# A fused decoder-layer step: the low split of the latent queries moved from GpSimd to VectorE, with one semaphore per gathered page

## Chip, cores and metric

The kernel runs on the 8 cores of one Trainium2 chip. Each core has TensorE (PE), VectorE (DVE), ScalarE (ACT), GpSimd (POOL) and SyncE (SP), each with a program of its own that it follows in order, and 16 DMA engines. The engines meet only at semaphores. The metric is the device time in microseconds of the slowest core. Every core runs the same program on other tokens; no core waits for another.

## What is computed

One layer of a hybrid decoder for two groups of requests that share weights: a prompt of 256 tokens and 8 sequences that each decode 8 tokens behind 1024 cached positions.

```
z = rmsnorm(x) @ w_in            # queries | kv latent | rope key | pooling | 2 gates
# decoding: latent attention over the cache, read through a page table (8 pages of 128)
q_lat = einsum('thd,rhd->thr', q_nope, w_uk)
s = (einsum('thr,lr->htl', q_lat, c_all) + einsum('thr,lr->htl', q_rope, kr_all)) * scale
o = einsum('thr,rhd->thd', softmax(mask(s)) @ c_all, w_uv)
merged = sigmoid(gA) * (o @ w_attn_out) + sigmoid(gB) * (pool_mix(u) @ w_pool_out)
x = x + merged @ w_o
x = x + conv_glu(rmsnorm(x))     # w_up (2048 x 11264), causal conv of 3, w_down
y = rmsnorm(x)
```

Everything is float32. D_MODEL is 2048, there are 16 heads, the latent has 512 columns, the rope key 64, D_FF is 5632. Each core holds one decoding sequence (8 tokens) and 32 prompt tokens with 2 tokens of halo, 42 tokens in all.

## The kernel before

**Slabs.** All weights stream through each core in 250 slabs of 128 x 2048 floats (1 MB) in an order written out by hand (`ORDER`, `STREAM`). The part that matters here: slabs 0 to 12 are the kv latent, the rope queries and the rope key; 13 to 20 the first eight of `q_nope`; then `uk` 0 (slab 21), `q_nope` 8 to 11, `uk` 1 (26), `q_nope` 12 to 15, `uk` 2 (31), `pool` 0 to 3, `uk` 3 (36), `pool` 4 to 7, `gate_a`, the group map, `gate_b`, `pool_out`, `uv`, `attn_out`, `w_o`, 88 slabs of `up` and 44 of `down`. SyncE issues the slab loads into a ring of eight buffers; the load of slab g waits until slab g - 8 was used (`slab_used`).

**The split.** A float32 product is made of faster products of rounded parts. For each slab ScalarE writes the rounded high part `w_hi` (three buffers), VectorE subtracts it from the slab to get `w_lo` in place of the slab, and TensorE multiplies both. The activations are split in the same way: for the latent queries ScalarE copies `qn32` to the high half of `qn_s` (`qh_done`), and another engine subtracts to get the low half (`ql_done`). `latent_queries` waits for `ql_done` before it touches a `uk` slab.

**One loop per engine.** Each of ScalarE, VectorE and TensorE runs over the slabs g = 0 to 251 and does, at each g, first the slab's own work and then whatever the tables put there: `evacuate` (ScalarE, PSUM to `z_sb`), `transposed` (TensorE, the list `TR`), and two slabs after each transpose its `take` (VectorE) or `take_page` (ScalarE). Transposes use two PSUM banks in turn; `bank_free` makes each wait until the transpose two places before it in `TR` was taken.

**GpSimd** has a program of its own: squares, copies, and then, once the rope key slab was used, sixteen indirect DMAs (L403 and L405) that gather eight pages of the cache (`c_pages`) and eight of the rope cache (`kr_pages`), whose buffers lie where earlier operands lay. Behind them in its order come the four subtractions of the query split (L411), then the pooling branch, the gates and the convolution. Before the change all eight gathers of a kind count on one semaphore, and every page transpose waits for all of them:

```python
if name == "page":
    pe.wait_ge(c_page_in, 16 * NPG)
```

The attention of the decoding tokens (`cached_scores`, from slab 41 on) needs all transposed pages.

Of the kernel before, what the change touches and what calls it, by code (L numbers as in the profile page):

```python
# [22 lines left out]
ALU = mybir.AluOpType  # L23
# [62 lines left out]
_k = AT["uk", 0]  # L86
for _n, _g in enumerate((1, 3, 4, 7, 8, 9, 12, 13)):
    TR.append((_k + _g, "page", _n))
for _n, _g in enumerate((14, 17)):
    TR.append((_k + _g, "kr_page", _n))  # L90
# [53 lines left out]
def program(nc, slabs, x_all, x_tok_in, vecs, consts, masks, g_kv, g_final, rows_in, pages_in, cache, cache_rope,  # L144
# [15 lines left out]
    with ExitStack() as ctx:  # L160
        def sem(name):
            return ctx.enter_context(nc.semaphore(name))
# [147 lines left out]
        x1_in, chist_in = sem("x1_in"), sem("chist_in")  # L310
        c_page_in, kr_page_in = sem("c_page_in"), sem("kr_page_in")
        raw_full = [sem(f"raw_full{s}") for s in range(RING)]
# [59 lines left out]
        def _(pool):  # L372
# [29 lines left out]
            for j in range(NPG):  # L402
                nc.gpsimd.indirect_dma_start(c_pages[:, j, :], None, cache, bass.IndirectOffsetOnAxis(  # L403
                    ap=idx[:, j:j + 1], axis=0)).then_inc(c_page_in, 16)
                nc.gpsimd.indirect_dma_start(kr_pages[:, j, :], None, cache_rope, bass.IndirectOffsetOnAxis(  # L405
                    ap=idx[:, j:j + 1], axis=0)).then_inc(kr_page_in, 16)


            for n in range(4):
                pool.wait_ge(qh_done, n + 1)  # L410
                nc.gpsimd.tensor_tensor(qn_s[:, 4 * n:4 * n + 4, 1, :], qn32[:, n % 2], qn_s[:, 4 * n:4 * n + 4, 0, :],  # L411
                                        ALU.subtract).then_inc(ql_done, 1)

# [365 lines left out]
        def _(dve):  # L779
# [186 lines left out]
            for g in range(NSLAB + 2):  # L966
# [67 lines left out]
                for n in range(2):  # L1034
                    if g == END["q_rope", n] + 4:
                        rotate(n)
                for j in range(4):
                    if g == AT["uk", j] + 4:
# [62 lines left out]
        def _(pe):  # L1101
# [154 lines left out]
            def transposed(t):  # L1256
# [3 lines left out]
                if name == "page":  # L1260
                    pe.wait_ge(c_page_in, 16 * NPG)
                    for r in range(RT):
                        last = nc.tensor.transpose(ps[:, bank, r * P:(r + 1) * P], c_pages[:, n, r * P:(r + 1) * P], ident(P))
                    last.then_inc(tr_done, 1)
                    return
                if name == "kr_page":
                    pe.wait_ge(kr_page_in, 16 * NPG)
                    for i in range(4):
# [336 lines left out]
```

## Time and profile before

| | us |
|---|---|
| median of 3 runs | 841.64 |
| lowest and highest of them | 840.7, 859.05 |
| span of the profiled execution, slowest core (1) | 854.2 |
| spans of the eight cores in it | 835.1 to 854.2 |
| busy in it: PE, DVE, ACT, POOL | 695.4, 648.7, 572.6, 210.5 |
| bytes moved by that core | 268.41 MB |

The span runs from a core's first to its last instruction. The profiled execution is one run of its own; its own time is not listed apart from its span, and it was a long one beside the median. Busy times are sums over the whole span and say nothing on which engine is waited for in a stretch; for that the views by stretch and the waits are read.

### The profile page before, as it was taken

The page shows a single profiled execution, that of the slowest core. Times are in us where ns is not written, and L with a number is a line of the kernel's source. Part 1 is how long each engine was busy: PE and PEld are TensorE (multiplying, and loading weights), DVE is VectorE, ACT ScalarE, POOL GpSimd, SP SyncE. Part 2 cuts the span into 40 slices and gives each one's busy share as a digit, 9 for nine tenths or more (in the row PEclk, how much of TensorE's full clock was granted, in tenths as well). Part 3 has the DMA queues.
Part 4 walks back from the last instruction along what each step waited for, and adds up shares of the span by engine and source line. Part 5 has one row for each costly group of instructions (what it writes and reads, how often), then busy time and mean ns, then how long its engine had stood idle before and what let it go on. Part 6 is the DMA issues. An engine that isn't in the chain of part 4 may idle for free.

```text
span 854.2 us, 8037 instructions; the slowest of 8 cores (835.1 to 854.2 us)
## 1 busy us (share of the span) xinstructions
PE 695.4 (81%) x2846; PEld 420.6 (49%) x2846; DVE 648.7 (76%) x508; ACT 572.6 (67%) x520; POOL 210.5 (25%) x209
## 2 busy tenths in 40 slices
PE   4799829999999987987878778778777777887696
PEld 3477516765567546644434425444444434443342
DVE  5656846996878877898885867778877777997786
ACT  3634627985858787777775756666765666976564
POOL 4100550116101045000004324444224444010010
PEclk9788767889999988899988887889888889899999
DMA  8967997998989999899999998999999999999993
GB/s 256 313 228 242 324 287 235 337 340 308 326 300 298 330 336 324 274 331 348 341 331 336 344 342 288 343 341 340 331 335 333 343 330 331 333 335 346 341 344 124
DMA packets 41849, 268.41 MB, mean 314 GB/s; under 512 B 6817, under 2 KB 7243, under 8 KB 10279
## 3 DMA queue, kind: packets, MB, share of 16 engines
q1 hardware_dynamic: 38274, 264.76, 92.3%
q0 software_dynamic: 896, 2.36, 0.9%
q10 hardware_dynamic: 2640, 0.78, 0.4%
q8 instruction: 23, 0.38, 0.2%
q14 instruction: 16, 0.13, 0.1%
HBM read 267.23 MB, written 0.65 MB: 314 GB/s over the span
## 4 chain that ended last, share of the span: by engine, by line
PE 29%; DVE 23%; DMA 14%; POOL 13%; ACT 11%; issue 10%; ACTq 2%; SPq 0%; DVEq 0%; POOLq 0%
PE ps L1103 27%; DVE w_lo L783 18%; DMA raw<-in_slabs 13%; ACT w_hi L506 8%; POOL aext L476 7%; POOL conv L489 2%; POOL conv_term L487 1%; ACTq L517 1%; DVE sum L820 1%; POOL aext L477 1%; DMA xT<-in_x_all 1%; ACT h_hi L506 1%; PE ps L1291 1%; POOL conv L492 1%; DVE aext L820 1%
## 5 line engine op out<-in xcount | busy, mean ns | idle before, releaser
L783 DVE TENSOR_TENSOR w_lo<-raw,w_hi 128x2048 fp32r<-128x2048 f32 (+1 forms) x258 | 566.4, 2221 | 160.2 <-ACT w_hi L506 159.6
L506 ACT ACTIVATE w_hi<-raw 128x2048 fp32r<-128x2048 f32 (+1 forms) x259 | 467.8, 1841 | 94.2 <-DMA raw<-in_slabs 39.2
L1103 PE MATMUL ps<-w_hi,h_stack 128*84 128x512 f32 x352 | 113.8, 452 | 49.0 <-ACT w_hi L506 46.4
L476 POOL TENSOR_SCALAR aext<-aext,cst 128x8 f32<-128x8 f32 x11 | 62.1, 5647 | 271.2 <-DVE aext L820 271.2
L1103 PE MATMUL ps<-w_lo,h_stack 128*84 128x512 f32 x352 | 111.8, 444 | 14.5 <-DVE w_lo L783 12.1
L1103 PEld LDWEIGHTS ps<-w_hi,h_stack 128*84 128x84 f32 x352 | 58.9, 177 | 83.8 <-issue 63.4
L1103 PEld LDWEIGHTS ps<-w_lo,h_stack 128*84 128x84 f32 x352 | 53.9, 170 | 68.3 <-DVE w_lo L783 47.6
L1103 PE MATMUL ps<-w_lo,h_own 128*84 128x512 f32 (+1 forms) x256 | 75.9, 422 | 6.0 <-DVE w_lo L783 5.9
L1103 PE MATMUL ps<-w_hi,h_own 128*84 128x512 f32 (+1 forms) x256 | 80.1, 439 | 0.0
L1103 PE MATMUL ps<-w_hi,hid_stack 128*84 128x512 f32 (+1 forms) x220 | 59.9, 403 | 5.7 <-ACT w_hi L506 5.6
L1103 PE MATMUL ps<-w_lo,hid_stack 128*84 128x512 f32 (+1 forms) x176 | 50.8, 411 | 16.0 <-DVE w_lo L783 14.9
L1103 PEld LDWEIGHTS ps<-w_lo,h_own 128*84 128x84 f32 (+1 forms) x256 | 42.8, 170 | 29.9 <-DVE w_lo L783 10.3
L1103 PEld LDWEIGHTS ps<-w_hi,h_own 128*84 128x84 f32 (+1 forms) x256 | 41.4, 172 | 18.8 <-issue 5.4
L740 ACT ACTIVATE silu<-conv 128x168 f32<-128x168 f32 x11 | 3.8, 343 | 64.8 <-POOL conv L492 64.8
L1103 PEld LDWEIGHTS ps<-w_hi,hid_stack 128*84 128x84 f32 (+1 forms) x220 | 30.2, 141 | 29.9 <-issue 11.8
L1103 PEld LDWEIGHTS ps<-w_lo,hid_stack 128*84 128x84 f32 (+1 forms) x176 | 23.2, 146 | 41.3 <-DVE w_lo L783 30.9
L498 POOL TENSOR_TENSOR x<-x,g_fin 42x512 f32<-42x512 f32 x4 | 9.1, 2266 | 114.1 <-ACT z_cos L764 114.1
L506 ACT ACTIVATE z_sb<-ps,rstd_rows 84x512 f32<-84x512 f32 (+1 forms) x38 | 25.6, 673 | 11.0 <-PE ps L1103 10.8
L460 POOL TENSOR_SCALAR gate<-gate 128x168 f32<-128x168 f32 x8 | 10.8, 1346 | 85.0 <-ACT gate L690 85.0
L1291 PEld LDWEIGHTS ps<-cst,z_sb 84*128 84x128 f32 (+1 forms) x192 | 21.1, 148 | 14.2 <-issue 8.0
L1291 PE MATMUL ps<-cst,z_sb 84*128 84x84 f32 (+1 forms) x192 | 23.9, 250 | 4.2 <-ACT z_sb L506 4.2
L403 POOL DMA_INDIRECT c_pages<-in_cache,page_rows x8 | 12.0, 1495 | 57.5 <-PE ps L1103 55.6
(239 smaller groups left out, 752.3 us busy)
## 6 DMA issues: line engine op xcount, KB each, us to landing
raw<-in_slabs SPq DMA_DIRECT2D x246, 1024.0 KB, 11.9
raw<-in_slabs SPq DMA_DIRECT2D x12, 256.0 KB, 14.9
xT<-in_x_all SPq DMA_DIRECT2D x4, 528.0 KB, 8.4
raw<-in_slabs SPq DMA_DIRECT2D x1, 512.0 KB
cst<-in_consts SPq DMA_DIRECT2D x1, 418.0 KB, 11.2
x<-in_x_tok SPq DMA_DIRECT2D x1, 336.0 KB
out_y<-x SPq DMA_DIRECT2D x1, 168.0 KB
out_y<-x ACTq DMA_DIRECT2D x1, 168.0 KB
```

Of the source, the lines that this page charges most:

```text
L403: nc.gpsimd.indirect_dma_start(c_pages[:, j, :], None, cache, bass.IndirectOffsetOnAxis(ap=idx[:, j:j + 1], axis=0)).then_inc(c_page_in, 16)
L460: nc.gpsimd.tensor_scalar(g, g, 0.5, 0.5, ALU.mult, ALU.add).then_inc(gate_done, 1)
L476: own.add(nc.gpsimd.tensor_scalar(halo, halo, const("flag", 1), None, ALU.mult))
L477: own.add(nc.gpsimd.tensor_copy(e[:, :, 0:NH], chist[:, f, :]))
L487: own.add(nc.gpsimd.tensor_tensor(cv_t[:, :, :], e[:, :, i:i + TOK], tap[i], ALU.mult))
L489: own.add(nc.gpsimd.tensor_tensor(out, out, cv_t[:, :, :], ALU.add))
L498: nc.gpsimd.tensor_tensor(x1[:, at], x1[:, at], g_fin[:, at], ALU.mult).then_inc(y_gain, 1)
L506: return nc.scalar.activation(out, in_, ACT.Copy, scale=scale)
L783: return nc.vector.tensor_tensor(out, a, b, op)
L820: return nc.vector.tensor_reduce(out, in_, axis=AX.X, op=ALU.add)
L1103: return nc.tensor.matmul(out, lhs, rhs, start=start, stop=stop, skip_group_check=True)
L1291: last = nc.tensor.transpose(ps[:, bank, i * m:(i + 1) * m], z[0:m, i * P:(i + 1) * P], ident(m))
```

## The change

Three things. The four subtractions that make the low half of the latent queries move from GpSimd's program, where they stood behind the gathers, to VectorE's loop, at the step of the same g at which ScalarE makes the high half. Each page of `c_pages` gets a semaphore of its own and each half of `kr_pages` one, and a page transpose waits for its own page alone. And the page transposes are put at other slabs: pages 0 to 7 at `uk` 0 plus 2, 4, 6, 8, 9, 12, 13, 14 instead of plus 1, 3, 4, 7, 8, 9, 12, 13, and the two of `kr_pages` at plus 16 and 17 instead of 14 and 17. The list `TR` is sorted by slab, so the order of the transposes among themselves, and with it which one each `bank_free` waits for, changes too.

```diff
-for _n, _g in enumerate((1, 3, 4, 7, 8, 9, 12, 13)):
+for _n, _g in enumerate((2, 4, 6, 8, 9, 12, 13, 14)):
     TR.append((_k + _g, "page", _n))
-for _n, _g in enumerate((14, 17)):
+for _n, _g in enumerate((16, 17)):
     TR.append((_k + _g, "kr_page", _n))
...
-        c_page_in, kr_page_in = sem("c_page_in"), sem("kr_page_in")
+        c_page_in = [sem(f"c_page_in{j}") for j in range(NPG)]
+        kr_page_in = [sem(f"kr_page_in{j}") for j in range(2)]
...
             for j in range(NPG):
                 nc.gpsimd.indirect_dma_start(c_pages[:, j, :], None, cache, bass.IndirectOffsetOnAxis(
-                    ap=idx[:, j:j + 1], axis=0)).then_inc(c_page_in, 16)
+                    ap=idx[:, j:j + 1], axis=0)).then_inc(c_page_in[j], 16)
                 nc.gpsimd.indirect_dma_start(kr_pages[:, j, :], None, cache_rope, bass.IndirectOffsetOnAxis(
-                    ap=idx[:, j:j + 1], axis=0)).then_inc(kr_page_in, 16)
-
-
-            for n in range(4):
-                pool.wait_ge(qh_done, n + 1)
-                nc.gpsimd.tensor_tensor(qn_s[:, 4 * n:4 * n + 4, 1, :], qn32[:, n % 2], qn_s[:, 4 * n:4 * n + 4, 0, :],
-                                        ALU.subtract).then_inc(ql_done, 1)
+                    ap=idx[:, j:j + 1], axis=0)).then_inc(kr_page_in[j // 4], 16)
...
+                for n in range(4):
+                    if g == END["q_nope", n] + 5:
+                        dve.wait_ge(qh_done, n + 1)
+                        tt(qn_s[:, 4 * n:4 * n + 4, 1, :], qn32[:, n % 2], qn_s[:, 4 * n:4 * n + 4, 0, :], ALU.subtract
+                           ).then_inc(ql_done, 1)
...
                 if name == "page":
-                    pe.wait_ge(c_page_in, 16 * NPG)
+                    pe.wait_ge(c_page_in[n], 16)
...
                 if name == "kr_page":
-                    pe.wait_ge(kr_page_in, 16 * NPG)
+                    pe.wait_ge(kr_page_in[n], 16 * 4)
```

`END["q_nope", n] + 5` is slab 21, 25, 30 and 35 for n = 0 to 3; the `uk` slabs that need the result are 21, 26, 31 and 36.

## Rows read from the trace of the kernel before

**Rows 1.** The page: span, and granted clock and DMA share in 40 slices.

```profile
span 854.2 us, 8037 instructions; the slowest of 8 cores (835.1 to 854.2 us)
...
PEclk9788767889999988899988887889888889899999
DMA  8967997998989999899999998999999999999993
```

**Rows 2.** Chain of waits, core 1, in order of time: start, us, what.

```profile
115.47 11.94 issue
...
370.98 16.62 DMA raw<-in_slabs
```

**Rows 3.** Timeline of core 1, PE: start, us, line, operation [idle before <-releaser].

```profile
110.46 1.22 PE L1103 MATMUL ps<-w_lo,h_own 128*84 128x512 f32 x4
127.41 2.00 PE L1103 MATMUL ps<-w_hi,qn_stack 128*84 128x512 f32 x4 [15.74 <-issue]
...
134.26 0.70 PE L1263 MATMUL ps<-cst,c_pages 128*128 128x128 f32 x4
...
143.43 1.32 PE L1103 MATMUL ps<-w_hi,qn_stack 128*84 128x512 f32 x4
...
168.96 0.70 PE L1263 MATMUL ps<-cst,c_pages 128*128 128x128 f32 x4
...
180.28 0.70 PE L1269 MATMUL ps<-cst,kr_pages 128*64 128x128 f32 x4
```

**Rows 4.** Timeline of core 1, ACT.

```profile
111.54 0.33 ACT L506 ACTIVATE qn_stack<-qn 128x168 fp32r<-128x168 f32 x1
```

**Rows 5.** Timeline of core 1, POOL.

```profile
85.85 1.18 POOL L403 DMA_INDIRECT c_pages<-in_cache,page_rows  x1 [55.64 <-PE ps L1103]
...
104.24 3.21 POOL L405 DMA_INDIRECT kr_pages<-in_cache_rope,page_rows  x1 [6.68 <-issue]
...
123.44 0.94 POOL L405 DMA_INDIRECT kr_pages<-in_cache_rope,page_rows  x1 [6.46 <-issue]
...
125.87 0.94 POOL L405 DMA_INDIRECT kr_pages<-in_cache_rope,page_rows  x1 [0.27 <-issue]
126.83 0.53 POOL L411 TENSOR_TENSOR qn_stack<-qn,qn_stack 128x168 fp32r<-128x168 f32 x1
138.03 2.12 POOL L411 TENSOR_TENSOR qn_stack<-qn,qn_stack 128x168 fp32r<-128x168 f32 x1 [10.67 <-ACT qn_stack L506]
```

**Rows 6.** Timeline of PE on core 0, then on core 2.

```profile
123.62 2.00 PE L1103 MATMUL ps<-w_hi,qn_stack 128*84 128x512 f32 x4 [12.54 <-POOL qn_stack L411]
...
122.32 2.00 PE L1103 MATMUL ps<-w_hi,qn_stack 128*84 128x512 f32 x4 [17.12 <-POOL qn_stack L411]
```

**Rows 7.** Stretches of core 1: busy PE, PEld, DVE, ACT, POOL; clock, DMA share, GB/s.

```profile
110.00:140.00 30.00, 14.26 (x62) 9.62 (x61) 12.48 (x9) 14.26 (x11) 11.50 (x9) 0.63 0.76 239
200.00:260.00 60.00, 58.26 (x257) 37.58 (x256) 44.53 (x41) 42.23 (x55) 18.99 (x24) 0.97 0.91 301
320.00:352.00 32.00, 27.01 (x189) 22.39 (x188) 25.18 (x20) 23.42 (x28) 12.92 (x13) 0.77 0.87 292
```

**Rows 8.** The same columns for core 3.

```profile
110.00:140.00 30.00, 20.20 (x99) 13.22 (x100) 14.44 (x12) 17.20 (x14) 5.48 (x5) 0.80 0.87 274
```

**Rows 9.** Instructions on tile hid_stack, DVE: min/median/max ns, first and last start.

```profile
L783 DVE TENSOR_TENSOR hid_stack<-hid,hid_stack x11: 325/326/328, 478.1 to 733.0; 128x168 fp32r<-128x168 f32 x11
```

**Rows 10.** Timeline of core 1, DVE.

```profile
104.34 2.28 DVE L783 TENSOR_TENSOR w_lo<-raw,w_hi 128x2048 fp32r<-128x2048 f32 x1
...
111.67 6.70 DVE L783 TENSOR_TENSOR w_lo<-raw,w_hi 128x2048 fp32r<-128x2048 f32 x3 [1.02 <-ACT w_hi L506]
...
178.88 2.29 DVE L783 TENSOR_TENSOR w_lo<-raw,w_hi 128x2048 fp32r<-128x2048 f32 x1 [1.55 <-ACT w_hi L506]
...
181.75 0.22 DVE L783 TENSOR_TENSOR u<-u,ps 128x60 f32<-128x60 f32 x1
```

**Rows 11.** Spans and mean granted clock by core.

```profile
core 1: 854.2 us, clock 0.879
...
core 3: 843.1 us, clock 0.919
```

## Prediction

> **What bounds the kernel now.** I read the page first. DMA is at nine tenths or more in almost every slice [rows 1], so over the whole program the weight slabs (1 MB each, 250 of them, one ring of eight buffers) set the end, and a change can only pay where the slab transfers stand still or where it moves the compute that makes them stand still. The slices that are not full lie in the first 45% of the span. Second, the chain of waits in order of time [rows 2]: its first piece of slab DMA after the start is at 371 us. Everything between the first microseconds and 371 us is compute, and the largest piece on it that belongs to no engine is 11.94 us of "issue" from 115.47 us. Third, the engines around that place. TensorE's last matmul before it begins at 110.46 us, and the next, the first latent-query slab (`uk` 0), begins at 127.41 us after 15.74 us idle [rows 3]. It waits for `ql_done`. GpSimd supplies that with its subtraction at 126.83 us, and the operand of that subtraction had been ready since ScalarE's copy of 111.54 us, 0.33 us long [rows 4]; GpSimd is late because its program has sixteen page gathers ahead of it, from 85.85 us to 126.81 us [rows 5]. Most gathers take 0.9 to 3.2 us with 0.27 us between them, and two stood 6.5 us longer for room [rows 5]. So the hole is a queue-order hole: 0.53 us of arithmetic behind 41 us of gathers. The same idle time stands on every core, from 12.54 us on core 0 to 17.12 us on core 2 [rows 6].
>
> What that hole costs the slab stream is read in the stretches [rows 7]: from 110 to 140 us core 1's DMA share is 0.76, which is 0.24 x 30 = 7.2 us of standing still, because the eight buffers are full and none is freed. On core 3 it is 0.87, so 3.9 us [rows 8]; the eight cores, read the same way, lie between these two. Later holes exist too: 0.09 x 60 = 5.4 us from 200 to 260 us and 0.13 x 32 = 4.2 us from 320 to 352 us on core 1 [rows 7]. There the ring is full because compute (softmax, latent values) is behind.
>
> **The change, part by part.** *The subtraction moves.* GpSimd loses four subtractions of 0.53 to 2.12 us [rows 5]; they gate TensorE at the first `uk` only, since at the other three the operand came in time. VectorE gains four. The same shape on VectorE elsewhere (128x168, two inputs) takes 0.325 us [rows 9], so 1.3 us in all. VectorE is in order: at slab 21 it does the slab's own `w_lo` (first of three from 111.67 us, 2.23 us each [rows 10]), so until 113.9 us, and then the new subtraction, until 114.25 us. Its new wait, for ScalarE's copy, is over by 111.87 us [rows 4], so it costs nothing there. `uk` 0 can then start at 114.3 us instead of 127.41: the stall shrinks from 15.74 to about 2.7 us, and TensorE moves forward by 13.1 us. For cores 0 and 2 the same residue leaves 9.8 and 14.4 us [rows 6].
>
> *What takes from that.* Behind the new VectorE waits stand the next slab's `w_lo` and every PSUM reading of that engine, and TensorE waits for both. For the second and the fourth, ScalarE now has a page's copy ahead of the query copy in the same step (pages 0 and 5 are taken there), so VectorE may wait for TensorE's page transposes through ScalarE. No row shows it. Bounds: nothing, if `w_lo` (2.2 us) covers it, and about 2 us each, one such subtraction's length; I take 0.3 us for each of the four subtractions and nothing for these waits, so 1.3 us, since the copy is next in ScalarE's queue.
>
> *The respaced transposes.* The page transposes alternate between two banks with the other transposes, and each waits until the transpose two places before it was taken. In the new order, the second `kr_page` stands right behind `pool` 0 and the first `kr_page`, and so waits for VectorE's taking of `pool` 0, which is issued one slab later. Before, it waited for a page copy that was long done. In the trace of before this `kr_page` ran at 180.28 us [rows 3], and VectorE's taking of `pool` 0 ended at 181.97 us, behind a `w_lo` that began at 178.88 us [rows 10]. Price: 181.97 - 180.28 = 1.7 us, between nothing (VectorE a slab ahead) and 2.5 us. I take 1.7.
>
> *The semaphores.* A wait per page instead of one for all eight. Page 0's transposes began at 134.26 us with no idle time of their own [rows 3], though they waited for all eight, so all had landed by then. In the new order page 7 is at the place of the first `kr_page`, about 171.6 us in the old trace, two slots behind 168.96 [rows 3], less 13 = 158 us. The last gather can slip by over 20 us before anything waits. With a single counter page 0 would have stood at 121 us waiting until about 128 us; with its own it needs the first gather only, issued at 85.85 us [rows 5]. So these semaphores are what lets the 13.1 us stand; alone they are worth nothing.
>
> *Clock.* The granted clock from 110 to 140 us is 0.63 of full speed [rows 7], and after the stall four matmuls take 2.00 us instead of 1.32 [rows 3] for about three such groups: some 2 us. The residue of 2.7 us may keep or save that; nothing is taken, 2 us is the far end.
>
> **The sum.** TensorE's stream moves forward on core 1 by 13.1 - 1.3 - 1.7 = 10.1 us, on core 0 by 6.8, on core 2 by 11.4. This reaches the end only as far as the slab stream moves forward too. The stream gets the 7.2 us of the hole back at once (core 3: 3.9); after that it is ahead of its old self by less than compute is, so the ring is less full at the later holes, and the 5.4 and 4.2 us there shrink until both are equally far ahead: min(10.1, 7.2 + 5.4 + 4.2) = 10.1 us. From 371 us on the chain runs through slab DMA and the DMA slices are full, so whatever the stream has gained by then it keeps to the end; the last transfers and the closing norm are untouched. On the weaker cores the compute term binds first (core 0, 6.8 us). The slowest core of the profiled execution is core 1, with 854.2 us, where core 3 has 843.1 [rows 11]; that execution is 12.6 us above the median of the shown runs, 841.64 us, and its time around the span is not listed, so I carry over the difference, not the total. With 10 us on core 1 and 7 on the weakest, I take 9: 841.64 - 9 = 832.6 us, 1.1% less.
>
> **A rule against the change.** VectorE's subtractions and the gathers meet: the gather that began at 104.24 us took 3.21 us, and ended 0.83 us behind a `w_lo` that began at 104.34 us and took its usual 2.28 [rows 5, 10]; the last gathers, while VectorE stood idle, took 0.94 us [rows 5]. So a gather gives way and `w_lo` does not, even where the gather was first. The change fills VectorE's idle 15 us beside the last gathers, which then slip by up to 2.3 us each, some 5 us with three, against over 20 us of room: nothing in the sum.
> The Trainium skill, page "SBUF — State Buffer", section "Who interferes with whom", says that a VectorE instruction with two SBUF inputs and a GpSimd one that reads SBUF exclude each other and whichever issues second is fully blocked. The row above agrees for the gather and not for VectorE; by the page's rule VectorE would be held too, and the time would be the third rival's below.
>
> **Rivals.** (1) *Only the hole comes back.* The later standing times are set by work that does not depend on how full the ring is, or the new bank wait grows. Then the gain is 3.9 to 7.2 us [rows 7, 8]: 834.4 to 837.7. For it: these holes lie 80 and 200 us later. Against it: the chain has no DMA before 371 us [rows 2]. (2) *More than the sum.* The clock term comes too and the 3.0 us of new costs hide: 13.1 + 2 = 15 us on core 1, so 826.6, and for over 2% (16.8 us) something not in the rows would be needed. (3) *Gathers hold VectorE.* Each of the last five gathers that now meets a subtraction holds it by its own 0.95 us: 4.7 us off, 9 - 4.7 = 4.3, 837.3 us. Against it, the 2.28 us just read. (4) *Slower: the gathers become the bound.* Two of sixteen stood about 6.5 us for room [rows 5], in the second case while the slab stream was about to run dry; now it never does. If room comes more slowly, each further such wait moves the last page by 6.5 us. TensorE begins to wait beyond 20 us of slip, and the kernel is slower than before from about 20 + 10 = 30 us, five further waits; with seven it is 45 - 30 = 15 us slower, 857 us. Against it: the first seven gathers went through with 0.27 us between them while the DMA was as full as it can be. (5) *It does not do what it says*: another release of `uk` 0 stands right behind, as `c_done` or `kr_done`; then 841.6. VectorE had done both before 111.67 us, so this is small.
>
> **How the numbers follow.** Forecast, 6.8 to 11.4 us off: 0.58. Rival 1, 0.16. Rival 2, 0.12. Rival 3, 0.06. Rival 4, 0.04. Rival 5, 0.04. The range from 825 to 839 us holds the forecast and most of rivals 1 to 3, and leaves rivals 4, 5 and the tail of 2 out. Over 2% faster (about what a measurement of this kernel can tell from no change; 824.8 us) is the far tail of rival 2 and of the forecast: 0.06. Over 2% slower is the worse half of rival 4: 0.03. Within 2%: 0.91.
>
> **What would show it.** After: TensorE's idle time ahead of `uk` 0 near 2.7 us and its release by VectorE; `uk` 0 at about 114 us on core 1, some 13 us earlier; DMA share from 110 to 140 us at 0.95 or more; the later low stretches smaller; a wait of 1 to 2 us ahead of the second `kr_page`, for VectorE; gathers of 2 to 3 us where there were 0.94. The forecast is wrong if the DMA share there fills and the end still does not move (a later hole grows by as much), if a page's transposes show idle time for a gather, or if `w_lo` takes more than 2.3 us beside a gather.

## The result and the profile after

The changed kernel takes 836.26 us (median of 4 executions), beside 842.49 us for the kernel before on the same chip: 6.2 us less, a ratio of 0.9929 with an interval of 0.99 to 0.9957. The forecast was 9 us less. In most executions of the second and third group of runs below one die, and in the profiled execution of the kernel before cores 0, 1, 6 and 7, had a lower granted clock than the rest and mostly longer spans, so the kernels of those groups are compared by the "span of a die" (the longest span of the four cores of a die, all four at a clock above 0.905; the median over such dies), the ratio of 1.0121 that was listed for one of them is not used, and the kernel before is also read on cores 2 to 5 alone (clock 0.917 to 0.924).

The page of the changed kernel, on its slowest core, core 3: span, then granted clock and DMA share in 40 slices [rows 1].

```profile
span 834.5 us, 8037 instructions; the slowest of 8 cores (826.2 to 834.5 us)
...
PEclk9799989999999986999988988889988889999998
DMA  8878999999999998999999999999999999999994
```

From the fifth slice to the last but one DMA is at nine tenths or more but in one slice (the sixteenth, 313 to 334 us); before, five of them were lower [rows 1]. Next the engines around the old hole. Timeline of PE on core 3 (start, duration, line, operation, idle before and what ended it) [rows 3, 6]:

```profile
109.73 2.00 PE L1103 MATMUL ps<-w_hi,qn_stack 128*84 128x512 f32 x4 [2.79 <-DVE qn_stack L778]
...
119.56 0.60 PE L1263 MATMUL ps<-cst,c_pages 128*128 128x128 f32 x4
...
166.91 1.01 PE L1269 MATMUL ps<-cst,kr_pages 128*64 128x128 f32 x4 [2.56 <-DVE u L778]
```

The first query product waits 2.79 us where it had waited 15.74 [rows 3], and VectorE releases it. The page transposes wait for no gather. The second `kr_page` has a new wait for VectorE, 2.38 to 2.56 us on all cores. Timeline of DVE on core 3, where the moved subtraction stands behind the slab's own split [rows 9, 10]:

```profile
107.14 2.29 DVE L778 TENSOR_TENSOR w_lo<-raw,w_hi 128x2048 fp32r<-128x2048 f32 x1 [0.99 <-ACT w_hi L501]
109.35 0.33 DVE L778 TENSOR_TENSOR qn_stack<-qn,qn_stack 128x168 fp32r<-128x168 f32 x1
```

Timeline of POOL on core 3: the seventh, eighth, fourteenth and last of the sixteen gathers [rows 5].

```profile
92.11 0.95 POOL L404 DMA_INDIRECT c_pages<-in_cache,page_rows  x1 [0.27 <-issue]
93.33 2.88 POOL L406 DMA_INDIRECT kr_pages<-in_cache_rope,page_rows  x1 [0.27 <-issue]
...
108.03 2.22 POOL L406 DMA_INDIRECT kr_pages<-in_cache_rope,page_rows  x1 [0.27 <-issue]
...
112.98 1.93 POOL L406 DMA_INDIRECT kr_pages<-in_cache_rope,page_rows  x1 [0.27 <-issue]
```

This is what I had not foreseen. The eighth and the fourteenth gather stood 6.68 and 6.46 us in the kernel before [rows 5]; here nothing stands between any two but 0.27 us. The sixteen gathers take 33.6 us from the first's start to the last's end (81.36 to 114.91); before they took 39.5 us on this core and 41 on core 1.

The stretches of core 1 (busy time of PE, PEld, DVE, ACT, POOL; clock, DMA share, GB/s) [rows 7], and the first of them on core 3 [rows 8]:

```profile
110.00:140.00 30.00, 24.89 (x138) 15.98 (x137) 25.10 (x23) 23.77 (x19) 3.04 (x2) 1.00 1.00 314
200.00:260.00 60.00, 58.78 (x268) 39.36 (x268) 48.97 (x44) 47.37 (x59) 6.06 (x5) 1.00 0.99 328
320.00:352.00 32.00, 27.94 (x150) 18.18 (x149) 29.03 (x25) 25.09 (x22) 2.38 (x5) 0.98 0.95 307
```

```profile
110.00:140.00 30.00, 28.11 (x144) 18.72 (x143) 26.34 (x22) 24.60 (x20) 4.36 (x3) 0.90 0.99 316
```

DMA no longer stands still between 110 and 140 us. TensorE's lead runs into a new limit right behind. The chain of waits on core 3 has slab DMA at 137 us, where before its first piece was at 356 us on this core and at 371 us on core 1 [rows 2]:

```profile
109.43 0.26 DVE qn_stack L778
...
109.73 5.43 PE ps L1103 x12
...
137.54 20.12 DMA raw<-in_slabs
...
166.91 1.01 PE ps L1269 x4
```

Between 100 and 185 us ScalarE's splits wait for a slab 7 to 13 times on each core (before: on seven cores never, on one once): the ring runs empty, and what TensorE is ahead beyond the slabs is lost.

One table for all that follows: the time for which DMA stands still, (1 - DMA share) x length of the stretch, in us; the median over the eight cores of one profiled execution. The last column adds the medians of fourteen stretches from 20 to 800 us. The share is given to 0.01, so an entry is good to about 0.3 us and a sum to about 1.

| kernel | 110-150 | 200-264 | 312-372 | 20-800 |
|---|---|---|---|---|
| before | 5.6 | 3.5 | 3.0 | 22.8 |
| before, cores 2 to 5 | 6.2 | 1.6 | 2.4 | 18.3 |
| changed | 0.0 | 1.3 | 3.6 | 15.4 |
| changed, old page places | 0.0 | 2.9 | 2.7 | 17.4 |
| semaphores only | 0.0 | 3.8 | 4.2 | 20.7 |
| move only | 7.6 | 5.8 | 2.4 | 30.3 |

From before to changed this is 7.4 us less, and the time fell by 6.2. That the two are so near is partly chance: most of the fall between 200 and 264 us comes from cores 0, 1, 6 and 7 of before (4.8 us there), and beside cores 2 to 5 the sum falls by 2.9 us only. The lower three rows are from one chip: move only stands still 12.9 us longer than the old places and takes 11.7 us longer; semaphores only 3.3 and 2.3 us. So there the account of the prediction, slab stream plus standing still, holds to about 1 us. What it got wrong is which part of the change fills the first hole, and what becomes of TensorE's lead.

The lead can be followed in VectorE's own work: the end of its 21st, 26th, 42nd, 81st and 241st split (`w_lo`) in us, the median over the cores. Behind the 21st stands the moved subtraction.

| kernel | 21st | 26th | 42nd | 81st | 241st |
|---|---|---|---|---|---|
| before, cores 2 to 5 | 107.2 | 136.5 | 180.5 | 311.5 | 805.2 |
| changed | 107.4 | 123.0 | 173.4 | 304.6 | 797.8 |
| changed, old page places | 110.7 | 127.2 | 175.4 | 310.6 | 803.6 |
| semaphores only | 110.6 | 132.6 | 176.5 | 311.7 | 804.9 |
| move only | 110.8 | 140.8 | 187.0 | 322.0 | 815.2 |

The changed kernel is 13.5 us ahead at the 26th split, 7.1 at the 42nd, 6.9 at the 81st and 7.4 at the 241st. About half of the lead is lost within sixteen slabs; what is left, close to the 6.2 us that DMA no longer stands still between 110 and 150 us, is kept to the end. Nothing is won at the later holes.

### The profile page after: what moved, and what is told of

Same layout as the page of the kernel before. It is cut to its first block, busy times and chain, and to the rows that moved or that the text cites. A ratio compares the mean times of both kernels' runs of the same rounds, so it can differ in the third digit from the quotient of the medians.

```text
span 834.5 us, 8037 instructions; the slowest of 8 cores (826.2 to 834.5 us)
## 1 busy us (share of the span) xinstructions
PE 678.1 (81%) x2846; PEld 406.5 (49%) x2846; DVE 650.8 (78%) x512; ACT 573.5 (69%) x520; POOL 210.1 (25%) x205
## 3 DMA queue, kind: packets, MB, share of 16 engines
q1 hardware_dynamic: 38274, 264.76, 94.4%
## 4 chain that ended last, share of the span: by engine, by line
PE 28%; DVE 21%; DMA 18%; POOL 13%; ACT 10%; issue 8%; ACTq 1%; SPq 0%; DVEq 0%; POOLq 0%
PE ps L1103 27%; DMA raw<-in_slabs 17%; DVE w_lo L778 16%; ACT w_hi L501 8%; POOL aext L471 7%; POOL conv L484 2%; POOL conv_term L482 1%; POOL aext L472 1%; DMA xT<-in_x_all 1%; DVE sum L815 1%; POOL conv L487 1%; ACT h_hi L501 1%; DVE aext L815 1%; POOL conv L480 1%; PE ps L1291 1%
## 5 line engine op out<-in xcount | busy, mean ns | idle before, releaser
L471 POOL TENSOR_SCALAR aext<-aext,cst 128x8 f32<-128x8 f32 x11 | 59.8, 5439 | 267.6 <-DVE aext L815 267.6
L1103 PE MATMUL ps<-w_lo,h_own 128*84 128x512 f32 (+1 forms) x256 | 72.2, 405 | 8.3 <-DVE w_lo L778 8.1
L1103 PE MATMUL ps<-w_hi,h_own 128*84 128x512 f32 (+1 forms) x256 | 74.8, 415 | 0.0
L1103 PEld LDWEIGHTS ps<-w_lo,h_own 128*84 128x84 f32 (+1 forms) x256 | 39.6, 159 | 32.7 <-DVE w_lo L778 14.6
L1103 PEld LDWEIGHTS ps<-w_hi,h_own 128*84 128x84 f32 (+1 forms) x256 | 38.2, 159 | 17.7 <-issue 3.7
L501 ACT ACTIVATE z_sb<-ps,rstd_rows 84x512 f32<-84x512 f32 (+1 forms) x38 | 25.7, 676 | 11.5 <-PE ps L1103 11.4
L404 POOL DMA_INDIRECT c_pages<-in_cache,page_rows x8 | 14.5, 1807 | 52.7 <-PE ps L1103 50.8
```

Source lines behind the costliest of these rows:

```text
L471: own.add(nc.gpsimd.tensor_scalar(halo, halo, const("flag", 1), None, ALU.mult))
L501: return nc.scalar.activation(out, in_, ACT.Copy, scale=scale)
L1103: return nc.tensor.matmul(out, lhs, rhs, start=start, stop=stop, skip_group_check=True)
```

## The experiments

My theory after the result: the change removes two things, GpSimd's subtraction behind the gathers and two waits between the gathers, and the second is tied to the semaphores, not to the move. The rival: the move does all, as forecast, and the waits went by chance.

**First group: the parts alone** (one chip, kernel before 850.58 us).

The old page places in the changed kernel:

```
-for _n, _g in enumerate((2, 4, 6, 8, 9, 12, 13, 14)):    # page
+for _n, _g in enumerate((1, 3, 4, 7, 8, 9, 12, 13)):
-for _n, _g in enumerate((16, 17)):                       # kr_page
+for _n, _g in enumerate((14, 17)):
```

> The change with the transposes back at the slabs they had before (only the move of the subtraction and the semaphores stay). The changed kernel's second kr_page transpose stands 2.56 us idle for VectorE's taking of pool 0, at slab 38, and TensorE's lead over the kernel before falls by about 4 us at slab 39 and by about 2 us from slab 41 on. Theory A (this wait is a net cost of about 2 us that reaches the end): no idle time over 0.5 us ahead of that transpose, lead at slab 41 some 2 us larger, time 1 to 2.5 us below the changed kernel, ratio to the kernel before 0.990 to 0.992. Rival B (slab landings between slabs 25 and 38 cap TensorE anyway, the wait only stands in for them): lead at slab 41 and the time as in the changed kernel, ratio 0.993.

Measured 843.47 us, 0.9912 (0.9892 to 0.9932). The wait of the second `kr_page` is gone (no idle time ahead of it), and the time is, within the intervals, what the whole change gives. That the 2.56 us lie where TensorE would have stood for slabs anyway is the likely reason; it is argued, as the two kernels were profiled on different chips.

Only the first `kr_page` one slab earlier:

```
-for _n, _g in enumerate((16, 17)):                       # kr_page
+for _n, _g in enumerate((15, 17)):
```

> The change with the first kr_page transpose one slab earlier (uk 0 plus 15 instead of 16), so that the second one stands two places behind it and not behind pool 0; all else as changed. Theory A: the 2.56 us wait for VectorE is gone, 1 to 2.5 us below the changed kernel, ratio 0.990 to 0.992. Rival B: 0.993. If it comes out as the run with all old places, the rest of the respacing is worth nothing; if that one is slower, the spacing of the pages is worth the difference.

Measured 844.14 us, 0.9924 (0.9904 to 0.9943), again without the wait. The page places decide nothing that these intervals can tell.

The semaphores alone, in the kernel before (the subtraction stays on GpSimd, the old places):

```
-c_page_in, kr_page_in = sem("c_page_in"), sem("kr_page_in")
+c_page_in = [sem(f"c_page_in{j}") for j in range(NPG)]
+kr_page_in = [sem(f"kr_page_in{j}") for j in range(2)]
...
-pe.wait_ge(c_page_in, 16 * NPG)
+pe.wait_ge(c_page_in[n], 16)
-pe.wait_ge(kr_page_in, 16 * NPG)
+pe.wait_ge(kr_page_in[n], 16 * 4)
```

> The kernel before with a semaphore per page, and nothing else: the subtraction stays on GpSimd behind the gathers, the transposes at their old slabs. In the kernel before two gathers stood 5 to 8 us longer than 0.27 us; in the changed kernel none did. If the shared counter made them wait, the gathers here end 7 to 12 us earlier, the hole ahead of uk 0 shrinks from 12.5 to 17 us to 4 to 9 us, and the time falls by 2 to 5 us, ratio 0.994 to 0.998. If the room in the queue made them wait and the changed kernel only had it free by its other timing, the waits and the hole stay and the ratio is 1.000.

Measured 845.75 us, 0.9929 (0.991 to 0.9948), more than was expected: all of the gain, or all but some 2 us of it, with the subtraction still behind the gathers. POOL on core 2, the last gather and the subtraction; then PE on the same core; then its stretch:

```profile
114.50 1.89 POOL L406 DMA_INDIRECT kr_pages<-in_cache_rope,page_rows  x1 [0.30 <-issue]
116.42 0.52 POOL L412 TENSOR_TENSOR qn_stack<-qn,qn_stack 128x168 fp32r<-128x168 f32 x1
```

```profile
117.00 2.00 PE L1104 MATMUL ps<-w_hi,qn_stack 128*84 128x512 f32 x4 [8.68 <-POOL qn_stack L412]
```

```profile
110.00:150.00 40.00, 31.02 (x160) 20.81 (x161) 30.58 (x23) 31.48 (x27) 10.48 (x6) 0.87 1.00 318
```

The queue-order hole is still there, TensorE stands 8.68 us for GpSimd (8.2 to 8.7 on the eight cores), and DMA does not stop for it here (on no core for more than 1.2 us). While TensorE stands, DMA goes on as long as the ring has buffers to fill. In the kernel before, TensorE's wait less DMA's standing still between 110 and 150 us is 8.1 to 10.5 us, core by core: an estimate of what the ring takes up at this place. The semaphores bring the stall, 12.5 to 17.1 us before, down to that size. The move then takes 5.4 us more off (the 26th split, 132.6 and 127.2 us), and 1.1 us of it is left at the 42nd.

The move alone (one counter for all pages of a kind, the old places):

```
-            for n in range(4):                 # GpSimd, behind the gathers
-                pool.wait_ge(qh_done, n + 1)
-                nc.gpsimd.tensor_tensor(... qn32 - qn_s hi ...).then_inc(ql_done, 1)
+                    if g == END["q_nope", n] + 5:   # VectorE
+                        dve.wait_ge(qh_done, n + 1)
+                        tt(... qn32 - qn_s hi ...).then_inc(ql_done, 1)
```

> The kernel before with the subtraction on VectorE and nothing else: one counter for all gathers of a kind, old places. uk 0 starts as early as in the changed kernel (2.8 us idle ahead of it). Page 0's transposes at slab 22 wait for all sixteen gathers: if the long waits of two gathers come back with the shared counter, TensorE stands there 3 to 8 us, the stream's hole is partly back, and the ratio is 0.994 to 0.998; if they do not come back, the last gather lands about 119 us, TensorE stands 1 to 3 us, and the ratio is that of the run with old places and semaphores, 0.990 to 0.994.

Measured 855.16 us, 1.0045 (1.0028 to 1.0062): slower, where a gain was expected. Core 2, POOL at the eighth and the fourteenth gather, then PE, then the stretch:

```profile
101.55 2.63 POOL L405 DMA_INDIRECT kr_pages<-in_cache_rope,page_rows  x1 [7.23 <-issue]
...
120.22 1.21 POOL L405 DMA_INDIRECT kr_pages<-in_cache_rope,page_rows  x1 [6.30 <-issue]
```

```profile
110.95 2.00 PE L1102 MATMUL ps<-w_hi,qn_stack 128*84 128x512 f32 x4 [2.79 <-DVE qn_stack L777]
...
130.73 1.08 PE L1262 MATMUL ps<-cst,c_pages 128*128 128x128 f32 x4 [13.97 <-DMA c_pages<-in_cache,page_rows]
```

```profile
110.00:150.00 40.00, 25.08 (x125) 17.71 (x126) 21.52 (x17) 21.95 (x18) 6.72 (x5) 0.76 0.82 249
```

The two waits are back. The first query product is as early as in the changed kernel, and twenty microseconds later page 0 stands 13.97 us for the last of eight gathers (12.5 to 14.9 us on the eight cores, 3 to 8 expected): the hole has moved, not gone.

**Second group: what the two waits are** (another chip, kernel before 844.7 us by the span of a die).

The change once more, for comparison:

> The changed kernel as it is, beside the same kernel before as the other three of this group, so that its ratio stands next to theirs. Theory of the holes (the time is the stream of slabs plus the stretches in which no DMA moves; medians over the cores: 22.8 us of such stretches before, 15.4 after): .991 to .993, with about 15 us of standing still, none of it between 110 and 150 us. Rival, that the wider page places cost something against the old places (.9912 there): .993 to .995, with about 2 us more of standing still than the 17.4 us measured with the old places.

Ratio 0.9921 (0.9892 to 0.995), span of a die 837.2 us. The standing still between 110 and 150 us is nil as expected. Its sum is 7.0 us and not 15, at a span that is no shorter: on this chip the stream itself takes longer, so the sum compares kernels on one chip only.

More room for the gathers' descriptors, one number of the kernel before:

```
-dynamic_dma_scratch_size=1024
+dynamic_dma_scratch_size=1408
```

> The kernel before with one number changed: the room that it sets aside for the gathers' descriptors is 1408 bytes a partition instead of 1024; one counter for all pages, the subtraction on GpSimd. Theory of the room: the two long waits of GpSimd (6 to 7 us ahead of the 8th and the 14th gather) come from that room; with 1.4 times as much the first wait moves to the 10th gather or later and is shorter, a second one has no place, the subtraction begins 5 us or more earlier and the ratio is .993 to .998. Theory of the counter: the waits come from many gathers in flight that count on the same semaphore, whatever the room; they stay at the 8th and the 14th gather with 5 to 8 us, and the ratio is .998 to 1.002.

POOL on core 6, the ninth and tenth gather, and PE:

```profile
94.95 3.17 POOL L403 DMA_INDIRECT c_pages<-in_cache,page_rows  x1 [0.30 <-issue]
101.93 0.95 POOL L405 DMA_INDIRECT kr_pages<-in_cache_rope,page_rows  x1 [3.81 <-issue]
```

```profile
115.30 2.00 PE L1103 MATMUL ps<-w_hi,qn_stack 128*84 128x512 f32 x4 [9.83 <-POOL qn_stack L411]
```

One wait of 3.5 to 4.6 us ahead of the tenth gather (on all eight cores), none at the eighth or fourteenth: the room counts. Span of a die 841.2 us (four dies), 0.996 of before, in the range that the theory of the room gave. DMA stands still for 0.4 us between 110 and 150 us, as little as with the semaphores; why the gain is only half of theirs is not shown.

A semaphore for each of the eight cache pages alone; the eight rope gathers still share one counter, in the kernel before:

```
-c_page_in, kr_page_in = sem("c_page_in"), sem("kr_page_in")
+c_page_in = [sem(f"c_page_in{j}") for j in range(NPG)]
+kr_page_in = sem("kr_page_in")
```

> The kernel before with a semaphore per page for the cache pages alone; the eight rope gathers still share one counter, the subtraction stays on GpSimd, the old places. If the waits come from gathers in flight on the same counter, the eight rope gathers still share one: a wait stays, later than the 8th gather or shorter, and the ratio lies between .993 and 1.0. If it matters only that no counter takes all sixteen gathers or that the pages have their own, both waits go, GpSimd has 0.3 us between all gathers, and the ratio is .991 to .995 as with all semaphores split. By the theory of the room alone nothing changes: both waits, ratio 1.0.

On all eight cores both waits are gone, about 0.3 us between all sixteen gathers, and the span of a die is 838.7 us, 0.993. The theory of the room alone, by which nothing would change, falls; that half of the gathers count on semaphores of their own is enough. So at 1024 bytes the two waits need both: a room for seven gathers, and a counter for the cache pages that eight gathers share.

The rest of the forecast's sum, a later hole that gives way. In the changed kernel with the old places, the low split of the latents goes to VectorE too:

```
-                    last = nc.gpsimd.tensor_tensor(... qlat - ol_s hi ...)     # GpSimd, 4 x 4
+                    if g == UV_SPLIT[j] + 1:      # VectorE
+                        dve.wait_ge(olh_done, j + 1)
+                        ... tt(... qlat - ol_s hi ...) ...
```

> The changed kernel with the old page places, and in addition the low split of the latents (4 groups of 4 subtractions of 128x168) moved from GpSimd to VectorE, where one takes 0.32 us instead of 1.2. With the old places alone TensorE stands 4.7 us ahead of the latents' products at about 322 us while GpSimd makes eight subtractions of 1.2 us, and DMA stands still 2.7 us between 312 and 372 us (median over the cores). Theory of the holes (each us of standing still that goes comes off the time, and the forecast's step that a later hole gives way): TensorE's wait falls to 1 to 2 us, the standing still to about 1, the ratio to .987 to .990. Rival, that TensorE's lead there is worth nothing because VectorE or the slabs are late next: the wait falls, the standing still stays over 2 us, ratio .991 to .993.

A miss: span of a die 840.1 us (three dies), 3 us more than the change beside it. The edit did not remove the wait at all. PE on core 4, and DVE:

```profile
319.01 2.47 PE L1099 MATMUL ps<-w_hi,o_lat_stack 128*84 128x128 f32 x16 [5.00 <-issue]
```

```profile
315.04 2.48 DVE L767 TENSOR_TENSOR w_lo<-raw,w_hi 128x2048 fp32r<-128x2048 f32 x1 [0.28 <-ACT w_hi L490]
317.45 1.46 DVE L767 TENSOR_TENSOR o_lat_stack<-q_lat,o_lat_stack 128x168 fp32r<-128x168 f32 x4
```

ScalarE's part was ready at 313.2 us, and the subtractions stand behind the next slab's split until 317.45. It tells nothing of the later hole, only that a step moved to an engine costs by its place in that engine's queue.

**Third group: bounds** (a third chip, kernel before 859.02 us, span of a die 844.3 us).

A ring of six slabs instead of eight, once with the changed kernel in the old places and once with the semaphores alone:

```
-RING, HI_RING = 8, 3
+RING, HI_RING = 6, 3
```

> The changed kernel with the old page places and a ring of six slabs instead of eight. Theory of the ring (slabs loaded ahead hide a stall of TensorE up to a bound that the ring sets; the forecast priced the stall, not the bound): TensorE stands about 3 us ahead of the first product with the split queries, which even six slabs hide, so DMA stands still 0 to 2 us between 110 and 150 us; the later holes (200 to 264, 312 to 372 us) grow by some us each; the time is 1 to 2.5 per cent above that with eight. Rival (the ring has nothing to do with it): no stretch changes, ratio .991.

> Semaphores only (subtraction on GpSimd, old places) with a ring of six slabs. TensorE stands 8 to 9 us ahead of the first product with the split queries, as with eight slabs. Theory of the ring: with eight slabs DMA stood still for none of it; six hold two slabs less, some 6 us of stream (about 3 us a slab), so now DMA stands still 3 to 6 us between 110 and 150 us, and the kernel is 3 to 6 us slower than the one with the subtraction moved and six slabs, where with eight slabs the two are 2 us apart (843.5 and 845.75). Rival (the subtraction's move is worth the same at any ring): the two stay 1 to 3 us apart and the hole stays under 1.5 us.

869.47 and 868.81 us; spans of a die 858.0 and 855.5. PE on core 3 ahead of the first query product, with the subtraction on VectorE, then on GpSimd:

```profile
107.52 2.00 PE L1103 MATMUL ps<-w_hi,qn_stack 128*84 128x512 f32 x4 [2.81 <-DVE qn_stack L778]
```

```profile
114.42 2.00 PE L1104 MATMUL ps<-w_hi,qn_stack 128*84 128x512 f32 x4 [9.28 <-POOL qn_stack L412]
```

Half of it as expected: a smaller ring costs some two and a half per cent (by the spans 1.016 of the kernel before, where eight slabs gave 0.991 on another chip), in other stretches (20 to 60 us: 8.6 us of standing still against 4.4). The other half is a miss: with six slabs too DMA stands still for next to none of the 7.4 to 9.3 us that TensorE waits with the semaphores alone (0.2 us between 110 and 150), and the move is worth nothing (855.5 us without it, 858.0 with it). So the number of buffers by itself is not what bounds the stall that is covered. One reading fits: what counts is how many buffers are empty when the stall begins. With six slabs ScalarE's splits had waited for a slab 2 to 5 times on every core between 60 and 112 us, so the ring had run empty ahead of the stall; with eight, in the kernel before and with the semaphores only, they never had. No run varied this alone, so it stays open. At six slabs the move adds nothing to the semaphores; at eight it adds 2.3 us, which the intervals do not tell from nothing.

Of the low split of the latents only the last two groups on VectorE, one slab's step earlier than in the miss above and with a semaphore of their own, in the changed kernel with the old places:

```
-            for j in range(4):                # GpSimd
+            for j in range(2):
                 split_latents(j)
+                for j in range(2, 4):         # VectorE
+                    if g == UV_SPLIT[j]:
+                        dve.wait_ge(olh_done, j + 1)
+                        ... tt(... qlat - ol_s hi ...).then_inc(oll_late, 1)
```

> The changed kernel with the old places, and of the low split of the latents only the last two groups on VectorE, ahead of the slab's split at that step instead of behind it. With all four behind it TensorE still stood 5.0 us there. Theory of the holes: TensorE's wait at about 320 us falls from 4.7 to 2 to 3 us, DMA's standing still between 312 and 372 us falls by 1 to 2 us, ratio .988 to .991. Rival (VectorE is late next: 8 subtractions of 0.36 us, 2.9 us, delay its slab splits): standing still as before or longer, ratio .991 to .995.

846.2 us (845.72 to 850.45) against 859.02 (855.66 to 862.78), and a span of a die of 835.8 us, 0.990. PE on core 1 with the old places alone (first group), and its stretch:

```profile
322.47 2.47 PE L1103 MATMUL ps<-w_hi,o_lat_stack 128*84 128x128 f32 x16 [4.71 <-issue]
```

```profile
312.00:372.00 60.00, 48.91 (x294) 34.55 (x292) 53.89 (x43) 46.18 (x44) 11.73 (x12) 0.92 0.95 321
```

The same with two groups moved:

```profile
319.81 1.39 PE L1112 MATMUL ps<-w_hi,o_lat_stack 128*84 128x128 f32 x16 [2.17 <-ACT z_sb L503]
...
324.06 1.39 PE L1112 MATMUL ps<-w_hi,o_lat_stack 128*84 128x128 f32 x16 [1.34 <-issue]
```

```profile
312.00:372.00 60.00, 48.53 (x305) 32.73 (x304) 59.04 (x53) 48.28 (x46) 6.93 (x3) 1.00 0.99 338
```

The wait falls to 2.17 us, with a second of 1.34 us behind it, and the standing still from 2.7 to 0.6 us (median over the cores). VectorE is busy 59 of these 60 us: there is no more to move there. It did not run beside the change as it is, whose 0.991 on another chip is too near to 0.990 to rank the two. In its own group it is 3.6 us (span of a die) ahead of the changed kernel with half the room, below. On cores 0 to 3 of these two its 81st split ends 1.9 us earlier, and its 89th and 96th 3.9 us earlier: 2.0 us are won at this hole and kept.

Half the room for descriptors in the changed kernel:

```
-dynamic_dma_scratch_size=1024
+dynamic_dma_scratch_size=512
```

> The changed kernel as it is with half the room for the gathers' descriptors, 512 bytes a partition instead of 1024. Known so far: one counter and 1024 bytes, waits at the 8th and the 14th gather; one counter and 1408 bytes, one wait of 4 us at the 10th; a semaphore per page and 1024 bytes, none. If the room is given back gather by gather once pages have semaphores of their own, 512 bytes bring waits from the 4th gather on, many and short (1 to 4 us each), the last gather ends 3 to 10 us later, the ratio is .993 to 1.0. If semaphores of their own do away with the bound altogether, GpSimd has 0.3 us between all gathers and the ratio is .991 to .993. If what counts is gathers on one counter still in flight, the same.

POOL on core 2, the fourth, fifth and last gather, and PE, the last four pages' transposes:

```profile
92.37 0.95 POOL L406 DMA_INDIRECT kr_pages<-in_cache_rope,page_rows  x1 [4.16 <-issue]
97.80 0.95 POOL L404 DMA_INDIRECT c_pages<-in_cache,page_rows  x1 [4.47 <-issue]
...
144.81 0.95 POOL L406 DMA_INDIRECT kr_pages<-in_cache_rope,page_rows  x1 [0.31 <-issue]
```

```profile
138.24 0.60 PE L1263 MATMUL ps<-cst,c_pages 128*128 128x128 f32 x4
149.72 0.60 PE L1263 MATMUL ps<-cst,c_pages 128*128 128x128 f32 x4
152.70 0.60 PE L1263 MATMUL ps<-cst,c_pages 128*128 128x128 f32 x4
155.31 0.60 PE L1263 MATMUL ps<-cst,c_pages 128*128 128x128 f32 x4
```

Seven waits of 2.9 to 9.1 us on this core, from the fourth gather on: at this room they come also where each page has its semaphore. The last gather is issued at 144.81 us, some 30 us later than with 1024 bytes, and no transpose waits for it. 850.13 us against 859.02, span of a die 839.4 us against 844.3 (0.994): by the spans some 2.6 us less gain than the change gave on another chip (7.5), and the rest is kept. Here the move should count: with the subtraction behind these gathers TensorE would have stood past 145 us. That follows from the order of GpSimd's program; no run has it.

## Why the prediction was right, and where it failed

**The hole and its release: right.** The stall ahead of the first query product went to 2.79 us (2.7 forecast), released by VectorE; DMA share between 110 and 140 us is 0.99 to 1.00; the first query product began between 106.4 and 109.7 us on all cores. On core 1 that is 108.14 us, where about 114 was forecast: 6.5 of the 19 us lie ahead of the place, where nothing was changed. Over the cores its median start went from 122.9 to 107.7 us. VectorE's subtraction took 0.33 us, and its wait for ScalarE's copy cost nothing, as said. With the wait gone the granted clock between 110 and 140 us rose from 0.63 to 1.00 on core 1 (0.80 to 0.90 on core 3); what that alone was worth is not shown, as TensorE soon waits for slabs.

**"These semaphores are what lets the 13.1 us stand; alone they are worth nothing": half right, half wrong.** Without them the move made the kernel 0.45% slower, with page 0 standing 13.97 us where I had put 7. But alone they gave 0.9929, and the move on top of them 2.3 us, which the intervals do not tell from nothing: the part that was to bring the whole gain is not the one that brought it. The step that failed is that I took the two gaps of 6.5 us in GpSimd's rows [rows 5] for a matter of room which the change does not touch. They hang on the shared counters as well: with semaphores only the two gaps were gone, the subtraction began at 116.42 us (core 2), and the stall that was left, 8.68 us, was covered.

**The sum, 9 us: too large.** 6.2 us were measured, which is outside the forecast's own 6.8 to 11.4 us and lies in rival 1 ("only the hole comes back", 3.9 to 7.2 us): it is by that rival that the range held. The term that failed is min(10.1, 7.2 + 5.4 + 4.2). The first hole gave what it had (5.6 us, or 6.2 on cores 2 to 5). The later ones gave nothing: 1.6, then 1.3 us between 200 and 264 us, and 2.4, then 3.6 us between 312 and 372 (before on cores 2 to 5, then changed). They had also been read too large: 5.4 us is core 1's, where core 3 showed 0.99 in the same stretch (0.6 us). The reason is in the chain: TensorE's lead of 13 us meets slabs that have not landed (20.12 us of slab DMA from 137.54 us), and by the 42nd split 7.1 us of it are left, about what the slab stream itself had won. Compute and slabs then come to the later holes equally far ahead, and the holes stay as they were. That of 312 to 372 us has a cause of its own, GpSimd's split of the latents. PE on core 3, before and after, waits as long for it:

```profile
320.24 2.48 PE L1103 MATMUL ps<-w_hi,o_lat_stack 128*84 128x128 f32 x16 [4.70 <-issue]
```

```profile
317.31 2.48 PE L1103 MATMUL ps<-w_hi,o_lat_stack 128*84 128x128 f32 x16 [4.70 <-issue]
```

Where two of its four groups were moved most of the hole went (2.7 to 0.6 us), and 2.0 us with it: a gain that takes another edit.

One reading of the page was wrong too, without bearing on the sum: the slices that are not full do not all lie in the first 45% of the span, as the 25th (512 to 534 us) shows 8 [rows 1].

**The second `kr_page`: right in kind, too small in size.** 2.56 us against 1.7, just beyond the bound of 2.5; but at the end it cost nothing that the intervals can tell (0.9912 and 0.9924 without the wait, 0.9929 and 0.9921 with it).

**Gathers beside VectorE.** Nine gathers of the changed kernel take 1.9 to 3.2 us on core 3, `w_lo` beside them 2.27 to 2.29, so rival 3 has no ground: the gather gives way, not VectorE. Over all eight cores a gather that began while a `w_lo` ran, or up to 0.09 us before one, ended 0.81 to 0.83 us behind it (the first of the sixteen 1.05); one that began 0.18 us or more ahead took its 0.94 to 1.00 us. So "even where the gather was first" holds for a gather that is first by little (in the kernel before one that was 0.32 us ahead waited too). The Trainium skill, page "SBUF — State Buffer", section "Who interferes with whom", has whichever issues second blocked; the rows agree for the gather alone. The slip of 5 us that I gave the gathers was more than made up by the two waits that went.

**Over 20 us of room for the last gather: right.** With half the descriptors' room it came 30 us later, and nothing waited. Rival 4's mechanism, more waits for room, was produced there, and its price did not come: seven waits instead of two, and still faster than before.

## What to carry to other kernels

A gap between the instructions of one queue is a cause of its own: before pricing a step that stands behind it, ask what each gap waits for and whether the change touches that, as here a semaphore's sharing did. Moving a late step off a queue and making that queue faster can be two cures for one hole; their gains do not add, and one without the other can put the same wait elsewhere. A lead that an engine wins is worth only what its input can follow; a later hole with a cause of its own needs an edit of its own.

## What the runs showed of the hardware that was not expected

Gathers issued by GpSimd stop when their descriptors' room is full: with shared counters the eighth waits at 1024 bytes a partition and the tenth at 1408; with a semaphore per page the fourth waits at 512. If every gather takes the same and none is given back by then, one gather of 128 rows takes more than 140.8 bytes (ten do not fit in 1408) and at most 146.3 (seven fit in 1024): an estimate from these three runs.

At 1024 bytes it depends on the semaphores when the room comes back. With shared counters, the waiting gather began 0.9 to 1.4 us after all but the youngest of those before it had landed, by the packets in the trace: six of seven and twelve of thirteen in the kernel before (core 1), eight of nine with 1408 bytes. With semaphores of their own, the eighth gather began at 93.33 us when two had landed, at 89.8 and 91.3 us; in the kernel before two had landed too (94.4 and 95.9 us) when the eighth could have begun at 97.8, and it waited until 104.24. With half the room and semaphores of their own, the fifth and the seventh gather (97.80 and 106.02 us, core 2) again began 0.9 us after all but the youngest before them had landed, so semaphores of their own do not make the room come back at once. The Trainium skill, page "DMA: Bandwidth & Descriptors", section "Why a DMA increments its semaphore by 16 and not by 1", asks for one semaphore per slot in flight, on the ground that a shared count can pass before its transfer has landed; here it is worth time too, 0.7% with nothing else changed. By which rule the room is given back, and why semaphores for half of the gathers are enough, stays open.
